# Order of work at two turns of a decoder layer: weight units before a split, and the way into the up projection

### What is the reference?

```python
def reference(x, c, w_ada, ...):
    mod = silu(c) @ w_ada + b_ada
    sh1, sc1, gt1, sh2, sc2, gt2 = split(mod, 6)
    h = rmsnorm(x, g_pre_mix) * (1 + sc1) + sh1
    y = token_mixer(h, w_in, ...)          # gates, linear attention, block attention, merge, w_o
    x = x + gt1 * rmsnorm(y, g_post_mix)
    h = rmsnorm(x, g_pre_ffn) * (1 + sc2) + sh2
    y = conv_ffn(h, w_up, w_conv, b_conv, w_down)
    x = x + gt2 * rmsnorm(y, g_post_ffn)
```

### Which lines change?

At stages 4, 12 and 20 VectorE does four units and then the split, and none at the stage after; before, this was so at stage 20 alone. TensorE gets one filler matmul ahead of the sums of quarter 1. At the turn, ScalarE loads the square root's table early, does the squares of the second token tile before any scaling of the first, and splits one scaling around a rounding; VectorE makes the first diagonal one step earlier; GpSimd's cast of the first up block waits for the second token tile; TensorE gets twelve fillers between the two halves of the transposes.

```diff
@@ gpsimd
                     pool.wait_ge(arr[W_UP % 4], fills(W_UP))
+                    pool.wait_ge(x2_ready, 5)
                     pool.tensor_copy(hi[:, W_UP % 4, :], raw[:, W_UP % 4, :]).then_inc(hi_done, 1)
@@ scalar
+            act.activation(stat[:, 8:9], eps[:, :], ACT.Sqrt)
             for b in range(4):
                 y_square(0, 0, b)
...
             y_root(0, 1)
-            act.wait_ge(mods_ready, 5)
-            h2_scale(0, (0, 1))
             for j in range(4):
...
             x2_root(1)
-            h2_scale(0, (2, 3))
+            act.wait_ge(mods_ready, 5)
+            h2_scale(0, range(4))
             h2_round(0)
             h2_round(2)
-            h2_scale(3, range(4))
+            h2_scale(3, (0, 1))
             h2_round(1)
+            h2_scale(3, (2, 3))
             h2_round(3)
@@ vector
-            LAST_UNITS = 20
+            LAST_UNITS = (4, 12, 20)
...
-                if 0 < w < W_LOW and w != LAST_UNITS + 1:
+                if 0 < w < W_LOW and w - 1 not in LAST_UNITS:
                     gate_out(w - 1)
...
-                for _k in range(4 if w == LAST_UNITS else 2):
+                for _k in range(4 if w in LAST_UNITS else 0 if w - 1 in LAST_UNITS else 2):
                     if next_unit < 4 * KT:
                         head_unit(next_unit)
                         next_unit += 1
-                if w == LAST_UNITS:
+                if w in LAST_UNITS:
                     gate_out(w)
                 split_lo(w + 3)
...
             gated(0, 1, 1, yt, G1)
+            token_scale(0)
             gated(0, 1, 2, yt, G1)
-            token_scale(0)
             y_sum(0, 1)
@@ tensor
                 if q < 3 and s == 6:
+                    if q == 0:
+                        pe.wait_ge(unit_done, 2 * KT - 1)
+                        spare(1)
                     first_sums(q + 1)
...
             for b in (0, 2, 4, 6):
                 scaled_T(b)
+            for j in range(12):
+                mm(ps[:, h2_place(1)[2], :], mT[:, 0, 0:P], mT[:, 0, :])
             pe.wait_ge(diag_ready, 2)
```

### What does the profiler show before the change?

How to read it: one execution, slowest core, us unless ns; L and a number is a source line. 1 busy time by engine, 2 the same in 40 slices (tenths; PEclk the granted TensorE clock), 3 DMA queues, 4 the chain that set the end, 5 groups by cost and what they waited for, 6 DMA issues and landing times.

```text
span 1483.0 us, 19918 instructions
## 1 busy us (share of the span) xinstructions
PE 1442.9 (97%) x7430; PEld 1230.4 (83%) x7430; DVE 1102.9 (74%) x1129; ACT 701.1 (47%) x710; POOL 86.8 (6%) x177
## 2 busy tenths in 40 slices
PE   4999999999999999999999999999999999999998
PEld 2878888888888888878788888888888888888886
DVE  6989979898898988855587777777777666555445
ACT  4443444453535455424565545544544555334443
POOL 3000001010101000000000000000000000000000
PEclk9999999999999999999999999999999999999999
DMA  9999979897979877866467767677775555555553
GB/s 362 387 354 364 316 235 322 279 309 254 312 258 312 266 246 251 311 231 227 155 218 250 235 221 242 199 236 235 235 237 174 195 189 189 191 197 197 188 193 129
DMA packets 235815, 367.05 MB, mean 248 GB/s; under 512 B 11487, under 2 KB 161505, under 8 KB 234994
## 3 DMA queue, kind: packets, MB, share of 16 engines
q1 hardware_dynamic: 215824, 294.69, 59.4%
q0 software_dynamic: 18848, 69.23, 13.5%
q10 hardware_dynamic: 1090, 2.40, 0.4%
HBM read 364.18 MB, written 2.10 MB: 247 GB/s over the span
## 4 chain that ended last, share of the span: by engine, by line
PE 90%; DMA 4%; DVE 3%; ACT 1%; issue 1%; SPq 0%; DVEq 0%; ACTq 0%
PE ps L1244 89%; DMA raw<-in_w_in 2%; DVE acc L769 2%; DMA raw<-in_w_moba_out 1%; DMA adar<-in_w_ada 1%; ACT hi L453 1%; DMA ada<-in_w_ada 0%; SPq L312 0%; ACT junk L626 0%; DVE acc_b L788 0%; PE ps L1470 0%; PE ps L1401 0%; SPq L281 0%; DVE lo L759 0%; ACT yt L672 0%
## 5 line engine op out<-in xcount | busy, mean ns | idle before, releaser
L1244 PE MATMUL ps<-hT,hi 128*128 128x512 f32 x1936 | 465.8, 393 | 1.1 <-DVE hT L1114 1.1
L1244 PEld LDWEIGHTS ps<-hT,hi 128*128 128x128 f32 x1936 | 356.4, 188 | 72.0 <-issue 2.3
L453 ACT ACTIVATE hi<-raw 128x2048 fp32r<-128x2048 f32 x116 | 222.2, 1916 | 288.9 <-DMA raw<-in_w_in 193.5
L759 DVE TENSOR_TENSOR lo<-raw,hi 128x2048 fp32r<-128x2048 f32 x117 | 267.0, 2285 | 67.8 <-ACT hi L453 67.8
L1244 PEld LDWEIGHTS ps<-hT,lo 128*128 128x128 f32 x1936 | 248.2, 191 | 9.4
L1244 PE MATMUL ps<-hT,lo 128*128 128x256 f32 x1936 | 251.1, 283 | 0.0
L1199 DVE TENSOR_TENSOR lo<-raw,hi 128x2048 fp32r<-128x2048 f32 x88 | 199.1, 2290 | 29.9 <-ACT hi L717 29.1
L1244 PE MATMUL ps<-hi,hT 128*128 128x512 f32 x768 | 186.6, 396 | 0.8 <-DVE hT L832 0.8
L1244 PE MATMUL ps<-hi,asp 128*128 128x512 f32 x704 | 175.9, 389 | 0.0
L1244 PEld LDWEIGHTS ps<-hi,hT 128*128 128x128 f32 x768 | 144.1, 190 | 31.8 <-issue 1.6
L717 ACT ACTIVATE hi<-raw 128x2048 fp32r<-128x2048 f32 x88 | 165.7, 1905 | 8.4 <-DMA raw<-in_w_up 7.5
(11 more groups left out here) (203 smaller groups left out, 1265.0 us busy)
## 6 DMA issues: line engine op xcount, KB each, us to landing
raw<-in_w_up SPq DMA_DIRECT2D x176, 512.0 KB, 4.4
raw<-in_w_in SPq DMA_DIRECT2D x162, 512.0 KB, 5.6
ada<-in_w_ada POOLq DMA_DIRECT2D x128, 512.0 KB, 4.8
raw<-in_w_down SPq DMA_DIRECT2D x88, 512.0 KB, 4.2
adar<-in_w_ada SPq DMA_DIRECT2D x64, 512.0 KB, 10.3
raw<-in_w_o SPq DMA_DIRECT2D x32, 512.0 KB, 4.8
raw<-in_w_gla_out SPq DMA_DIRECT2D x16, 512.0 KB, 5.0
raw<-in_w_moba_out SPq DMA_DIRECT2D x16, 512.0 KB, 5.4
```

Source lines behind the costliest of these rows:

```text
L453: act.activation(hi[:, w % 4, :], raw[:, w % 4, :], ACT.Copy).then_inc(hi_done, 1)
L759: dve.tensor_tensor(lo[:, w % 4, :], raw[:, w % 4, :], hi[:, w % 4, :].bitcast(F32), ALU.subtract).then_inc(lo_done, 1)
L1244: return pe.matmul(out_, lhsT, rhs, start=start, stop=stop)
```

### What were the times without the change?

| what | value |
|---|---|
| median of 3 runs | 1485.96 us (1483.83 to 1487.79) |
| the profiled execution, its span | 1484.98 us, 1483.0 us |
| busy: TensorE, VectorE, ScalarE, GpSimd | 97%, 74%, 47%, 6% |
| granted clock and transfers, 56 to 82 us | 0.98, 387 GB/s |
| granted clock and transfers, 82 to 89 us | 0.60, 387 GB/s |
| granted clock and transfers, 89 to 100 us | 1.00, 283 GB/s |
| granted clock, each of five stretches from 728 to 760 us | 1.00 |
| first sums and next 16 matmuls one quarter later (128.73 us) | 1.84 us, 3.93 us |
| unit transfers issued from 62.88 us (two), 40 to 90 us: median to landing | 11.6 us |

### Did it help?

The kernel needs nearly the same time, 0.33% less.

The changed kernel takes 1479.95 us (median of 14 runs, 1477.47 to 1488.55); the kernel before, timed beside it, 1485.26 us (14 runs, 1482.27 to 1487.79). The ratio is 0.9967, with a 95% interval of 0.9955 to 0.9979: 5.3 us faster by the medians, 3.1 to 6.7 us by the interval. The profiled execution took 1481.32 us, 3.66 us less than that of before.

The account below looks back on a forecast made before the run. TensorE, busy 97% of the span, was taken to bound the kernel, so only its standstills could gain: 5.0 us at quarter 0's end plus 0.4 us at the turn, 5.4 us, giving 1480.6 us, range 1478.8 to 1483.6.

Parts of the forecast that it names:

- The end of quarter 0: Gates, stages 6 to 8: units moved ahead of the split end TensorE's 3.60 us wait; stage 8 at 85.65 us, gaining 5.0 us.
- The same move in quarter 1 removes no wait: Gates, quarter 1: moving the last units ahead of the split there was said to remove no wait, so no gain.
- The turn: Turn to the up projection: earlier diagonals and the reordered rounding chain were to gain 0.4 us in all.
- The first diagonal's wait of 1.05 us: Turn to the up projection: the first diagonal comes before the last matmul, so its 1.05 us wait goes.
- the second diagonal sets the end: Turn to the up projection: it gains about 0.45 us from the squares no longer behind a scale.
- the reordered rounding: Turn, on ScalarE: the rounding chain starts later and gets that back by its new order.
- The clock did not fall there, so fillers buy nothing: Turn: the twelve fillers, about 2.7 us, gain nothing and may end 0.3 us behind the second diagonal.
- The rival, that the transfers can't follow: Transfers at 387 GB/s until 89 us lag; TensorE stands in quarter 1, clock falls: 1486.5 us; no separate chance given.

### Why was the prediction right in sum, and which steps failed?

The main cause of the measured gain is the order of VectorE's weight units in the gate stages, which come in four quarters: TensorE needs the units of the next quarter for its sums near the end of each, and no longer waits for them. With the gate stages alone changed the kernel took 1480.01 us against 1485.39 us (ratio 0.9953, 0.993 to 0.9977), as much as the whole change (0.9967, 0.9955 to 0.9979); with the turn alone changed the ratio was 0.9995 (0.9974 to 1.0016), and with the one filler of the gate stages alone 0.9994 (0.9975 to 1.0014). That the order has to change in both quarters is shown by the traces below rather than by the times: with only the units of stage 4 moved, and no filler, the ratio was 0.9976 (0.9954 to 0.9997), with the whole change but for the move at stage 12 0.9982 (0.9965 to 0.9999), and these intervals overlap that of the whole change.

- **The end of quarter 0, forecast at 5.0 us: right, at 4.67 us.** The forecast was that the last unit would end near 77.1 us, that the sums and stage 7 would run at the full clock, and that stage 8 would begin at 85.65 us, held by its token tile. The last unit ended at 77.45 us, the sums took 1.84 us, and stage 8 began at 85.97 us in place of 90.64 us, after 0.93 us of waiting for that tile. It began at 85.76 to 85.97 us in all five traces with the units moved and at 90.64 to 90.92 us in the three without; without the filler it was 85.93 us, so the filler adds nothing that shows. The missing 0.3 us is a split that began at 80.74 us in place of 80.48 us. The gain has two halves: the idle 3.60 us, and the clock, which had been at 0.60 from 82 to 89 us and is now 1.00. The sums and the 16 matmuls behind them alone took 3.3 us less (2.90 to 1.84 and 6.17 to 3.90). Some of both is given back: 0.93 us by the wait for the tile, 0.85 us by the filler, and 0.48 us as TensorE was that much later already at the end of stage 6 (74.95 in place of 74.47 us).
- **"The same move in quarter 1 removes no wait": wrong.** This is the move at stage 12, of the units that the sums of quarter 2 need. The forecast was read from the trace of before, where VectorE's last units of quarter 2 ended at 128.36 us and the sums began at 128.73 us, 0.4 us of slack. The change makes TensorE 4.67 us earlier, but VectorE's units come only 3.2 us earlier (125.69 to 122.45 us with only the units of stage 4 moved). So the slack is gone, which the forecast left out: without the move at stage 12 the sums waited 0.88 us in one kernel and 0.81 us, with all else of the change in place, in another. In the first the clock fell with it and 4.3 us were lost, in the second 1.03 us. With the move the units ended 2.2 us ahead of the sums, and the three traced kernels that have it show no wait there. Even with TensorE as late as before the slack was thin: in one execution with only the turn changed a weight block came late, the last units began 1.5 us later, and the sums waited 0.73 us with slow matmuls behind (5.47 us for 16 in place of 3.93).
- **The turn, forecast at 0.4 us: 0.40 us, but two of its terms were wrong and the sum came right by luck.** The first diagonal's wait of 1.05 us went, as forecast. The forecast was then that the second diagonal sets the end and gains about 0.45 us. Counted from the first square, it began 0.43 us earlier, but it took 0.61 us in place of 0.29, and TensorE started on it only 0.11 us earlier. In all four traces with the later cast it took 0.60 to 0.85 us and ended less than 0.1 us behind the cast; that the cast holds it up is read from these rows, as no run takes the cast alone out. The other 0.29 us came from the reordered rounding behind it (4.69 us in place of 4.98 us from there to the up projection), which the forecast had at no net gain. Nor does the second diagonal still set the end: in the trace without the move at stage 12 TensorE started on it another 0.24 us later, and the turn took the same 22.07 us.
- **"The clock did not fall there, so fillers buy nothing": wrong.** It took the idle time of before (1.76 us) for that of after. Counted from the first square of the turn, the first half of the transposes now starts 1.2 us earlier, and without the fillers TensorE stood 2.95 us, at 0.50 of the clock behind it, and came to the up projection 1.8 us later than with them: the turn took 23.89 us, longer than the 22.47 us of before. The fillers keep the gain of the turn; they do not add to it.
- **The later cast was not in the sum at all.** In two of four traced executions with the turn's code as before, GpSimd's cast came in at the moment of VectorE's fourth residual addition. The addition then took 2.43 us in place of 0.75 us, TensorE stood some 3.1 us and its clock fell, and the turn took 25.44 and 24.83 us in place of 22.47 us. In a third the cast took 2.48 us in place of 1.89, and in the fourth they did not meet (22.49 us). The change starts the cast behind the last addition; in all four traces that have it the additions took 2.74 us. The Trainium skill (SBUF — State Buffer, "SBUF: two separate sides") says that the port pair that VectorE and GpSimd share is an exclusive lock, held for a whole instruction by whichever starts first, if VectorE's has two inputs from SBUF and GpSimd's reads SBUF. The traces agree: the addition reads two such tiles and the cast one, the addition stood still for about the length of the cast, 1.7 of 1.89 us, and where the addition came first, the cast took longer. How often this happens in timed executions was not measured, and the turn alone moved the time by less than can be told.
- **The rival, that the transfers can't follow: did not come about.** From 80 to 130 us they ran at 387 GB/s in place of 362 GB/s, and TensorE waited for a late weight block only by way of the token tile of stage 8 (0.93 us). What the rival feared, TensorE standing in quarter 1 with a falling clock, did come with only the units of stage 4 moved, but through VectorE's order of work, with the transfers at 387 GB/s.
- **The sum, 5.4 us and 1480.6 us.** The medians moved by 5.3 us to 1479.95 us, the profiled pair by 3.5 us in span. The sum held because the kernel had the move at stage 12 and the fillers of the turn in it, which the forecast priced at nothing: in the traces 1.03 and 4.3 us were lost without the first and 1.8 us without the second, so part of the agreement is luck. That the profiled pair falls short lies mostly in waits for VectorE in the attention heads, behind the gate stages (1.4 us in the changed kernel's trace). They are not shown to be a price of the change: with only the filler added, where TensorE was no earlier, one of them took 1.43 us too, and without the twelve fillers of the turn, where TensorE was just as early, they did not show.

### What carries over to other kernels?

When a stall is taken away, the engine behind it arrives earlier everywhere after, so the slack at the next meeting point has to be read again with its new time, and the same repair may be needed there though its trace shows no wait yet. An idle gap of TensorE costs its length and, when the clock falls in it, more behind it that need not go with its length: here 3.3 us were lost in slow sums and matmuls behind 3.60 us of idle time, and 3.3 us as well behind 0.88 us. So a step that starts earlier but leaves a longer gap ahead of the next can lose what it won. Two engines that hold each other up show it as one instruction that is long in one execution and of normal length in the next: the four additions took 4.42 us in two of the traces with the old turn and 2.74 us in the other two. And moving one of the two can move the meeting: the later cast spared the additions and stretched the diagonal behind them.

### What did the runs show of the hardware that was not expected?

The length of an idle gap alone did not tell whether TensorE's clock would fall. Ahead of the sums of quarter 2, 0.88 us of waiting was followed by slow matmuls (6.44 us for 16), 0.81 us in another kernel by fast ones (3.93 us), and 0.73 us in a third by slow ones again (5.47 us); 0.93 us ahead of the sums of quarter 1 left it up, as did 1.76 us in the turn of the kernel before, while 2.95 us in the turn brought it to 0.50. A filler of 1.12 us in the midst of a gap (2.17 us before it, 0.27 us after) did not hold it either: the next 16 matmuls took 6.21 us. What decides between the short gaps was not settled.
